# The first feed-forward layer as seven half-size products, with its operands' sums made on the fly

**Profiler page.** The page is one execution under the profiler, slowest core; times in us unless marked ns, Lnnn a source line. Parts: engine busy times, 40 slices in busy tenths (PEclk is TensorE's granted clock), DMA queues, the critical chain, the costliest instruction groups (busy, mean ns, idle before and its releaser), DMA issues.

```text
span 2319.4 us, 34042 instructions
## 1 busy us (share of the span) xinstructions
PE 2263.5 (98%) x13314; PEld 1983.1 (86%) x13314; DVE 1256.6 (54%) x1868; ACT 929.0 (40%) x1624; POOL 99.8 (4%) x176
## 2 busy tenths in 40 slices
PE   8999999899998999999899999999999999999999
PEld 6888888788887888888688888788888889999999
DVE  6332455476654666777678453433333337656555
ACT  7533322366664454566534231421111214344442
POOL 0000000211100000000000000000000002111110
PEclk9999999999999999999999999999999999999999
DMA  4334322645537766898663241133333339777773
GB/s 168 107 107 137 129 81 84 157 130 136 164 95 209 232 220 232 267 267 265 228 236 109 86 151 38 36 127 121 115 121 136 131 127 341 224 210 243 221 240 121
DMA packets 219379, 379.51 MB, mean 164 GB/s; under 512 B 15203, under 2 KB 131811, under 8 KB 216588
## 3 DMA queue, kind: packets, MB, share of 16 engines
q1 hardware_dynamic: 193836, 328.27, 43.8%
q0 software_dynamic: 25440, 49.84, 7.5%
HBM read 270.33 MB, written 109.82 MB: 164 GB/s over the span
## 4 chain that ended last, share of the span: by engine, by line
PE 49%; DVE 1%; ACT 0%; DMA 0%; issue 0%; DVEq 0%
PE acc L146 15%; PE acc L147 15%; PE acc L148 15%; PE late_acc L148 1%; PE late_acc L147 1%; PE late_acc L146 1%; DVE xn_lo L1867 1%; DMA merged<-s_y_T 0%; DVE h_T L2406 0%; ACT xn_hi L1858 0%; PE acc L2241 0%; DVE h_T L2092 0%; ACT sums L2288 0%; ACT sums L2291 0%; DVE xn_lo L1865 0%
## 5 line engine op out<-in xcount | busy, mean ns | idle before, releaser
L146 PE MATMUL acc<-xn_hi,w_hi 128*128 128x512 f32 (+2 forms) x2172 | 764.2, 352 | 24.7 <-DVE xn_lo L615 10.2
L147 PE MATMUL acc<-xn_hi,w_lo 128*128 128x512 f32 (+2 forms) x2172 | 761.9, 351 | 0.0
L148 PE MATMUL acc<-xn_lo,w_hi 128*128 128x512 f32 (+2 forms) x2172 | 760.9, 350 | 0.0
L146 PEld LDWEIGHTS acc<-xn_hi,w_hi 128*128 128x128 f32 x2172 | 412.3, 190 | 80.6 <-issue 14.7
L148 PEld LDWEIGHTS acc<-xn_lo,w_hi 128*128 128x128 f32 x2172 | 411.9, 190 | 52.1
L147 PEld LDWEIGHTS acc<-xn_hi,w_lo 128*128 128x128 f32 x2172 | 412.3, 190 | 51.2
L146 PE MATMUL late_acc<-xn_hi,w_hi 128*128 128x512 f32 (+2 forms) x844 | 310.6, 368 | 3.0 <-DVE late_result_a L865 1.9
L148 PE MATMUL late_acc<-xn_lo,w_hi 128*128 128x512 f32 (+2 forms) x844 | 298.0, 353 | 0.0
L147 PE MATMUL late_acc<-xn_hi,w_lo 128*128 128x512 f32 (+2 forms) x844 | 297.3, 352 | 0.0
L181 DVE TENSOR_TENSOR w_lo<-w_raw,w_hi 128x1024 fp32r<-128x1024 f32 x114 | 139.5, 1224 | 114.5 <-ACT w_hi L176 113.4
L2307 ACT ACTIVATE u_pairs<-gates 128x512 f32<-128x512 f32 (+1 forms) x96 | 54.0, 563 | 345.2 <-DVE gates L2376 345.1
(11 more groups left out here) (263 smaller groups left out, 3219.6 us busy)
## 6 DMA issues: line engine op xcount, KB each, us to landing
w_raw<-in_w_tiles SPq DMA_DIRECT2D x114, 512.0 KB, 4.3
s_t_ops<-u_mixed SPq DMA_DIRECT2D x16, 1600.0 KB, 5.4
c_w<-s_ac SPq DMA_DIRECT2D x20, 1024.0 KB, 6.2
gates<-s_t_ops POOLq DMA_DIRECT2D x57, 320.0 KB, 4.8
xn_lo<-s_t_ops POOLq DMA_DIRECT2D x55, 320.0 KB, 4.6
w_raw<-in_w_ff SPq DMA_DIRECT2D x30, 512.0 KB, 5.0
u_pairs<-in_w_ff SPq DMA_DIRECT2D x26, 512.0 KB, 5.2
s_late_T<-late_result_s SPq DMA_DIRECT2D x20, 640.0 KB, 7.1
```

Source lines behind the costliest of these rows:

```text
L146: pe.matmul(out, w_hi, x_hi, start=first, stop=False)
L147: pe.matmul(out, w_lo, x_hi, start=False, stop=False)
L148: return pe.matmul(out, w_hi, x_lo, start=False, stop=last)
```

**Starting point.**

| | before |
|---|---|
| median of 3 runs | 2320.03 us (2319.32 to 2320.95) |
| the profiled execution, its own time | 2321.07 us |
| its span in the trace | 2319.4 us |
| TensorE busy (weight load beside it) | 2263.5 us, 98% (1983.1 us, 86%) |
| VectorE busy | 1256.6 us, 54% |
| ScalarE busy | 929.0 us, 40% |
| GpSimd busy | 99.8 us, 4% |
| moved by DMA | 379.51 MB, mean 164 GB/s |

**Task.**

```python
h = x + merged @ p['w_out']
hn = rms_norm(h, p['norm_ff_g'])
ff = jnp.square(jax.nn.relu(hn @ p['w_ff1'])) @ p['w_ff2']     # 1024 -> 4096 -> 1024
return h + ff
```

**Change tried.** The first layer becomes seven products too. The 4096 features are taken in four blocks of 1024; each block is a two-by-two block product of 28 steps, seven products of four steps. Four of the seven inner operands are sums that are made once, during the output product, from the scaled rows of h and stored in DRAM; the weight sums are made on VectorE from four quarters that are loaded per block. The results share PSUM: a product goes on in the regions where the one before ended, with no start flag where they are chained, and after each product ScalarE copies the regions out (three of seven) or VectorE adds an earlier copy to them or applies relu (four of seven). Relu, root and square are then applied to the results, and the square u is stored plainly, as four quarters per pair. The second layer loads one or two quarters of u and makes the inner sums itself, on VectorE, beside the weight sums (`add_pieces`). Its ring has five buffers instead of six. Splitting of the first two steps is done during the last tile of the output product.

```diff
+    pe.matmul(out, w_hi, x_hi, start=first, stop=False, skip_group_check=onto)
+    pe.matmul(out, w_lo, x_hi, start=False, stop=False, skip_group_check=onto)
+    return pe.matmul(out, w_hi, x_lo, start=False, stop=last, skip_group_check=onto)
 
...
 class FeedForward:
...
+    BLOCKS, PER, HALF, UNIT, RING = 4, 28, T // 2, T // 4, 5
+    INNER = (1, 0, 4, 3, 2, 5, 6)
+    FRESH = (True, True, False, False, False, True, False)
+    PARTS = {0: 0, 2: 1, 3: 2}
+    RESULTS = {1: (0, 0), 4: (1, 1), 5: (2, 3), 6: (3, 2)}
+    FIRST = BLOCKS * PER
+    PAIRS = FF // P // 2
+
     PRODUCTS = (
-        ((0, 3), ALU.add, 0, ((0, 0, ALU.add), (1, 1, ALU.add))),
-        ((1, 3), ALU.subtract, 4, ((0, 0, ALU.add),)),
-        ((3,), None, 2, ((0, 0, ALU.add), (1, 0, ALU.add))),
-        ((2, 3), ALU.add, 5, ((1, 0, ALU.add), (1, 1, ALU.subtract))),
-        ((0, 1), ALU.add, 6, ((0, 0, ALU.subtract), (0, 1, ALU.add))),
-        ((0,), None, 1, ((0, 1, ALU.add), (1, 1, ALU.add))),
-        ((0, 2), ALU.subtract, 3, ((1, 1, ALU.add),)))
-    STEPS = len(PRODUCTS) * PAIRS
-    RING = 6
+        ((0, 3), ALU.add, False, (0, 3), ALU.add, False, ((0, 0, ALU.add), (1, 1, ALU.add))),
+        ((1, 3), ALU.subtract, False, (2, 3), ALU.add, False, ((0, 0, ALU.add),)),
+        ((3,), None, False, (0, 2), ALU.subtract, True, ((0, 0, ALU.add), (1, 0, ALU.add))),
+        ((2, 3), ALU.add, False, (0,), None, False, ((1, 0, ALU.add), (1, 1, ALU.subtract))),
+        ((0, 1), ALU.add, False, (3,), None, False, ((0, 0, ALU.subtract), (0, 1, ALU.add))),
+        ((0,), None, False, (1, 3), ALU.subtract, False, ((0, 1, ALU.add), (1, 1, ALU.add))),
+        ((0, 2), ALU.subtract, True, (0, 1), ALU.add, False, ((1, 1, ALU.add),)))
+    STEPS = FIRST + len(PRODUCTS) * PAIRS
+    OF_FIRST = FIRST // 4
...
+    def weights(self, n):
+
+        if n >= self.FIRST:
+            r = (n - self.FIRST) % self.RING
+            if len(self.PRODUCTS[(n - self.FIRST) // self.PAIRS][0]) == 2:
+                return self.w_raw2[r][:, 0:512], self.w_sum2, self.sums_until(n, 0)
+            return self.w_raw2[r][:, 0:512], self.w_in2[r], 16 * ((n - self.FIRST) // self.RING + 1)
...
+    def inner(self, n):
+
+        if n >= self.FIRST:
+            r = (n - self.FIRST) % self.RING
+            if len(self.PRODUCTS[(n - self.FIRST) // self.PAIRS][3]) == 2:
+                return self.t_raw2[r][:, 0:self.HALF], self.t_sum2, self.sums_until(n, 3)
+            return self.t_raw2[r][:, 0:self.HALF], self.t_in2[r], 16 * ((n - self.FIRST) // self.RING + 1)
+        s = n % self.RING
...
+            pieces = self.PRODUCTS[n // self.PAIRS][3]
...
+            if len(pieces) == 2:
+                lo, hi = pieces
+                pool.dma_start(self.t_raw2[r].rearrange("p (q t) -> p q t", q=2), self.u_T[p, :, lo:hi + 1:hi - lo]).then_inc(self.t_in2[r], 16)
...
+        def load_quarter(q, b):
+            to = (self.a11, self.a12[:], self.a21[:], self.a22[:])[q]
+            sp.dma_start(to, self.a["w_ff1"][b, :, q]).then_inc(self.quarter_in[q], 16)
+
+        def store_result(b, i):
+            d, q = self.RESULTS[i]
+            sp.wait_ge(self.curved, 16 * b + 4 * d + 4)
+            sp.dma_start(self.u_T[4 * b:4 * b + 4, :, q].rearrange("f p t -> p f t"), self.result[d % 2]).then_inc(self.u_out[d % 2], 16)
...
     def tensor(self, pe):
...
+            j, k, length = self.place(n)
+            onto = n < self.FIRST and not self.FRESH[j % 7]
+            s = n % self.RING
             pe.wait_ge(self.w_low, n + 1)
             pe.wait_ge(self.t_low, n + 1)
             for b, bank in enumerate(self.banks):
...
+                if k == 0 and j == 0:
+                    pe.wait_ge(m.read, UP_UNITS + NG * (KD - 1) + max(0, b - 4))
+                elif k == 0 and self.by_scalar(j - 1):
+                    pe.wait_ge(self.copied, 8 * self.copies_until(j - 1) + b + 1)
+                elif k == 0:
+                    pe.wait_ge(self.read, 8 * self.reads_until(j - 1) + b + 1)
...
                 mm = three_products(pe, bank, self.w_hi[s][:, rows], self.w_lo[s][:, rows],
+                                    self.t_hi[s][:, cols], self.t_lo[s][:, cols], k == 0 and not onto, k == length - 1, onto)
+                if k == length - 1:
+                    mm.then_inc(self.full, 1)
...
+    def high_halves(self, act, n):
+        s = n % self.RING
+        raw, ready, count = self.inner(n)
+        act.wait_ge(ready, count)
+        act.activation(self.t_hi[s], raw, ACT.Identity).then_inc(self.t_high, 1)
+        raw, ready, count = self.weights(n)
+        act.wait_ge(ready, count)
+        act.activation(self.w_hi[s], raw, ACT.Identity).then_inc(self.w_high, 1)
...
+        for n in range(2, self.STEPS):
+            if n == 3:
+                self.first_inner(act, 3)
+            if n >= self.RING:
+                j = self.ends(n, self.RING - 1)
+                if j is not None and self.by_scalar(j):
+                    copy(j)
+                self.step_done(act, n - self.RING)
+            if n == 11:
+                make_root()
...
+    def remainder_w(self, dve, n):
+        s = n % self.RING
+        dve.wait_ge(self.w_high, n + 1)
+        dve.tensor_tensor(self.w_lo[s], self.weights(n)[0], self.w_hi[s].bitcast(F32), ALU.subtract).then_inc(self.w_low, 1)
+
+    def remainder_t(self, dve, n):
+        s = n % self.RING
+        dve.wait_ge(self.t_high, n + 1)
+        dve.tensor_tensor(self.t_lo[s], self.inner(n)[0], self.t_hi[s].bitcast(F32), ALU.subtract).then_inc(self.t_low, 1)
...
+        def add_pieces(n):
+            w, w_op, w_turned, t, t_op, t_turned, _ = self.PRODUCTS[(n - self.FIRST) // self.PAIRS]
+            r, loaded = (n - self.FIRST) % self.RING, 16 * ((n - self.FIRST) // self.RING + 1)
+            if len(w) == 2:
+                dve.wait_ge(self.w_in2[r], loaded)
+                x, y = self.w_raw2[r][:, 0:512], self.w_raw2[r][:, 512:1024]
+                dve.tensor_tensor(x, y if w_turned else x, x if w_turned else y, w_op).then_inc(self.w_sum2, 1)
+            if len(t) == 2:
+                dve.wait_ge(self.t_in2[r], loaded)
+                x, y = self.t_raw2[r][:, 0:H], self.t_raw2[r][:, H:2 * H]
+                dve.tensor_tensor(x, y if t_turned else x, x if t_turned else y, t_op).then_inc(self.t_sum2, 1)
...
         for n in range(2, self.STEPS):
-            i, k = n // self.PAIRS, n % self.PAIRS
+            j, k, length = self.place(n)
+            block, i = divmod(j, 7)
+            ended = self.ends(n, self.RING - 1) if n >= 7 else None
+            if ended is not None and not self.by_scalar(ended):
+                read(ended)
+            if n < self.FIRST:
+                if i == 1:
+                    if k == 0:
+                        for q in (0, 2, 3):
+                            dve.wait_ge(self.quarter_in[q], 16 * (block + 1))
+                    dve.tensor_tensor(self.s1[:, k], self.a21[:, k], self.a22[:, k], ALU.add).then_inc(self.s_sum, 1)
+                self.remainder_w(dve, n)
+                if i == 1:
+                    dve.wait_ge(self.s_sum, 16 * block + 2 * k + 1)
+                    dve.tensor_tensor(self.s2[:, k], self.s1[:, k], self.a11[:, k], ALU.subtract).then_inc(self.s_sum, 1)
+                elif i == 3:
+                    dve.tensor_tensor(self.s2[:, k], self.a12[:, k], self.s2[:, k], ALU.subtract).then_inc(self.s_sum, 1)
+                elif i == 4:
+                    dve.tensor_tensor(self.a21[:, k], self.a11[:, k], self.a21[:, k], ALU.subtract).then_inc(self.s_sum, 1)
+                self.remainder_t(dve, n)
+            else:
+                self.remainder_w(dve, n)
+                self.remainder_t(dve, n)
             if n == 3:
-                remainders(n)
-            if n + 1 < self.STEPS:
-                add_quarters(n + 1)
-            j, f = divmod(k - self.RING, 4)
-            if i and 0 <= j < len(self.PRODUCTS[i - 1][3]):
-                dve.wait_ge(self.copied, 8 * (i - 1) + 2 * f + 2)
-                result(i - 1, j, f, self.staged[:, f], slice(0, H))
-            if n != 3:
-                remainders(n)
-            if 4 <= n < 9:
-                mix(1, 16 * (self.PAIRS - 1), NG * self.TILES, (n - 4,))
+                self.out.mix(dve, 3)
+            if self.FIRST <= n + 1 < self.STEPS:
+                add_pieces(n + 1)
+            for f in range(4):
+                if n >= 7 + f:
+                    ended = self.ends(n, self.RING - 1 + f)
+                    if ended is not None and not self.by_scalar(ended) and ended % 7 != 4:
+                        rectify(ended, f)
+            if n >= self.FIRST + self.PAIRS:
+                c, f = divmod(k - 4, 4)
+                p = j - 1 - self.OF_FIRST
+                if 0 <= c < len(self.PRODUCTS[p][6]):
+                    dve.wait_ge(self.copied, 8 * (self.copies_until(j - 1)) + 2 * f + 2)
+                    add_result(p, c, f, self.staged[:, f], slice(0, H))
...
```

(264 more changed lines are left out.)

341 lines of the change are left out of this document (105 added, 236 removed).

**After the run.** Run time went down by 1.1%.

The changed kernel takes 2294.24 us (median of 4 runs, 2293.90 to 2296.18); the kernel before took 2319.68 us beside it (4 runs, 2319.26 to 2320.95). The ratio is 0.9891 with a 95% interval of 0.9874 to 0.9908: 1.1% faster.

The account below looks back on a forecast made before the run. The prediction took TensorE to bound both feed-forward layers before the change, with a VectorE-ScalarE loop slowing the second after it. It summed 2320 - 61 + 35 = 2294 us, range 2260 to 2322 in 8 cases of 10.

Parts of the forecast that it names:

- The gain: First layer: from 456.8 us to 112 steps of 390.7 us, with 5 us allowed for what stays; about 61 us gained.
- the measure of the old first layer: Old first layer with its seam: 847.5 us after the output product, less 390.7 us for the second layer, leaves 456.8 us.
- The chained banks: First layer: should cost little; VectorE has some 78 us of work per 98 us block, readers run four steps ahead.
- The loop: Second layer: VectorE and ScalarE alternate; about 4.45 us with both sums, 3.68 with inner sum alone, against 3.49 on TensorE.
- The loss: Second layer: 46 us and 7 us lost to the loop, of which perhaps 18 us hidden, leaving 35 us.
- hidden by steps made ahead: Second layer: a lead of up to four steps, filled beforehand and once more during it, hides perhaps 18 us.
- The doubled loads: Second layer: the doubled inner loads are hidden behind the slower pace, so no time is added for them.

**Why the prediction was right, and where its steps were wrong.**

**The main cause of the outcome.** The first layer as seven half-size products gives TensorE 112 steps of 3.52 us, 394.1 us, in place of 32 tiles of 13.78 us (1604.59 to 1618.37 us in the old chain), 441 us; with its seams it fell from 448.1 to 399.6 us. About half of that gain was given back in the second layer, which went from 391.2 to 413.9 us: there VectorE's sums of the next step stood behind the remainders of the present one, so that ScalarE and VectorE worked in turn, 4.15 us a step where both sums are made, against 3.52 us on TensorE. With the sums put ahead of the remainders and nothing else changed the kernel took 2268.4 us, with the second layer back at 391.6 us; with ScalarE rounding the weights first and nothing else changed, 2268.8 us.

**The gain was forecast at 61 us and was 51.4.** The step that failed is the measure of the old first layer: 456.8 us, counted from the matmul at 1464.16 us, which was taken as the end of the output product. It is not. The chain leaves TensorE there because VectorE's next addition waited for that first group of the last tile; the output product itself ran to 1472.5 us, as the timeline shows. From there the old layer took 448.1 us, 8.7 less. The new one came out 1 us above its forecast, 396.7 us from its first matmul to the end of its last (1471.29 to 1868.00 us) against 395.7, because two further errors nearly cancel: its 112 steps take 394.1 us where 390.7 were put, from a step read as 3.49 us out of a window's count, and 2.6 us stay beside them where 5 were allowed.

**The chained banks were forecast to cost little, and did.** TensorE's waits show none at a product change within the first layer; VectorE was busy for 264 of 368 us of it, 72%, where the forecast had 78 of 98 us, 80%.

**The loop was forecast, with its engines and its order, and it was there.** Its size was off: 4.45 us a step with both sums against 4.15 measured, and with the inner sum alone 3.68 against 3.55 (2175.42 to 2178.97 us in the chain). The sum of durations counted the tail of each VectorE and ScalarE instruction, though the next one of the same engine starts within it: an addition of 512 columns is recorded with 0.69 us, but the next begins 0.60 us after it, and for 640 columns it is 0.82 and 0.74. The Trainium skill, in Perfetto Trace Analysis, section DVE / Act Engine Instruction, says that a record ends with the acknowledgement of the last write, and that the next instruction may begin to fetch earlier; the trace agrees, with an overlap of 0.08 to 0.09 us. In this loop a dependent instruction on the other engine started only behind the record's end: 0.08 us after the sum's end at 2276.96 us.

**The loss was forecast at 35 us and was 25.6**, 22.7 in the second layer and 2.9 at its start. The forecast took 46 and 7 us for the loop (by its own figures the second is 32 steps at 0.19 us, 6 us) and 18 as hidden by steps made ahead. With the measured turn and step, 48 steps at 0.63 and 32 at 0.03 us over TensorE's step make 31 us, which leaves some 6 us as hidden. That is an estimate, and no run took the hidden part by itself. So the loop was put some 22 us too high and what is hidden some 12 too high. In all, 9.6 us too much gain and 9.4 us too much loss cancel, which is luck; the layers also began 1.2 us earlier.

**The doubled loads were taken to be hidden, and were.** With one quarter of u loaded instead of two, and the sums still made from what the other half of the buffer held, the kernel took 2294.5 us against 2294.2.

**The waits in the trace name a late instruction and not the cause.** TensorE's records put 14.0 us on ScalarE's copies of PSUM at product changes. With those copies two steps earlier the kernel took 2294.8 us, and the waits turned into 30 of 0.4 us for VectorE's remainders.

**What to carry to other kernels.**

Where two engines prepare a ring of operands for a third, write down one step's chain through both in program order, from the first instruction that waits for the other engine round to itself: if that turn is longer than the third engine's step, a deep ring only postpones the loss, and busy shares of 63% and 47% do not show it. Making the next step's input ahead of the present step's remainder, or rounding first what is ready first, was worth 26 us here and cost no instruction. Take a stage's end from the timeline of the engine, not from where the chain of waits leaves it, and the length of a step from the distance of starts, not from the count of a window.

**What the hardware showed beyond that.**

With the sums put ahead of the remainders, the second layer's first 75 us run the DMA engines at their full share, and TensorE is busy throughout all the same. Windows of that kernel:

```profile
1871.00:1896.00 25.00, 25.00 (x173) 25.00 (x172) 25.00 (x39) 12.13 (x19) 2.84 (x4) 1.00 1.01 366
1896.00:1921.00 25.00, 25.00 (x172) 25.00 (x172) 18.69 (x29) 8.62 (x15) 6.04 (x10) 1.00 1.00 370
1921.00:1946.00 25.00, 25.00 (x173) 25.00 (x171) 22.47 (x34) 12.58 (x23) 3.70 (x7) 1.00 1.02 383
```

What VectorE waited for on DMA in these 75 us (sum, times, longest):

```profile
DVE ff_part_v L2593 <- DMA ff_part_v<-s_u_T: 5.8, 1, 5.8
DVE ff_w_s L2589 <- DMA ff_w_s<-in_w_ff: 2.2, 3, 1.0
```

At 366 to 383 GB/s and a share of 1.00 to 1.02 the loads were late for VectorE four times, by 8.0 us together, and the steps made ahead kept that from TensorE. Whether a faster step would wait for them was not tried.

TensorE's granted clock was low behind the long waits. In the changed kernel, behind the 7.15 us without a matmul that end at 1936.13 us:

```profile
1936.00:1941.00 5.00, 4.87 (x24) 4.90 (x25) 3.61 (x6) 3.54 (x9) 0.53 (x1) 0.68 0.88 306
```

```profile
1936.80 0.47 PE L150 MATMUL acc<-ff_far_t_lo,w_hi 128*128 128x320 f32 x1
1937.06 0.47 PE L148 MATMUL acc<-ff_far_t_hi,w_hi 128*128 128x320 f32 x1
```

The granted clock is 0.68 in these 5 us: matmuls follow each other first every 0.27 us and later every 0.147 us, that is at 1.2 and then at 2.4 GHz. It cost nothing measurable, since the loop set the pace: with the copies two steps earlier the waits were spread out, the clock was 1.00 from 1925 to 1975 us, and the time was the same.
